# A gated convolution: transposes of the tokens-first step six pieces later, its features the third quarter of the row

### What is the reference?

```python
def short_conv_mixer(x, w_in, k, w_out):
    S = x.shape[1]
    b, c, u = jnp.split(x @ w_in, 3, axis=-1)
    u = c * u
    up = jnp.pad(u, ((0, 0), (CONV_W - 1, 0), (0, 0)))
    conv = sum(k[j] * up[:, CONV_W - 1 - j:CONV_W - 1 - j + S] for j in range(CONV_W))
    return (b * conv) @ w_out
```

### What does the change do?

The tokens-first step still runs first on TensorE, but it now computes the third quarter of the features: `CONV_ORDER` gives the order of the quarters on VectorE and ScalarE, and the weight columns are laid out to suit. Its eight transposes stand behind piece 9 of the convolution instead of behind piece 3. VectorE and ScalarE finish the steps in the order 1, 2, 0, 3. The last step's first `low` (piece 14) moves into step 0, between its taps and its multiplication by b; ScalarE's `o_high(0)` moves from step 1 to step 3, behind the `high` of piece 15.

```diff
+CONV_ORDER = (1, 2, 0, 3)
@@ TensorE
                         if p == w0 + 3:
                             pe.wait_ge(token_copied, 4 * conv_no(sub) + 4)
                             pe.wait_ge(token_cu_ready, 2 * conv_no(sub) + 2)
+                        if p == w0 + 9:
                             for e, rows in enumerate((cu_tok, b_tok)):
...
@@ ScalarE
                 def o_high(s):
-                    act.wait_ge(conv_ready, n0 + s + 1)
-                    nc.scalar.activation(oT_hi[:, 2 * s:2 * s + 2, :], z, ACT.Copy).then_inc(oT_high_done, 1)
+                    n = CONV_ORDER.index(s)
+                    act.wait_ge(conv_ready, n0 + n + 1)
+                    nc.scalar.activation(oT_hi[:, 2 * n:2 * n + 2, :], z, ACT.Copy).then_inc(oT_high_done, 1)
...
                     if s >= 2:
-                        act.wait_ge(cu_ready, n0 + s)
+                        act.wait_ge(cu_ready, n0 + s - 1)
...
                     high(p + 5)
                     high(p + 6)
-                    if s == 1:
+                    if s == CONV_STEPS - 1:
                         o_high(0)
@@ VectorE
-                for s in range(CONV_STEPS):
-                    p, n, banks = w0 + 3 * s, n0 + s, FIRST_BANKS[s % 2]
+                for i, s in enumerate(CONV_ORDER):
+                    p, n, banks = w0 + 3 * s, n0 + i, FIRST_BANKS[s % 2]
...
-                        low(p + 5)
+                        if s < CONV_STEPS - 1:
+                            low(p + 5)
...
-                            k = conv_kT[:, layer, j, 2 * s + e:2 * s + e + 1]
+                            k = conv_kT[:, layer, j, 2 * i + e:2 * i + e + 1]
...
+                    else:
+                        low(w0 + 3 * CONV_STEPS + 2)
                     dve.wait_ge(tap_done, taps + 2 * CONV_W)
                     nc.vector.tensor_tensor(z, z, b, ALU.mult).then_inc(conv_ready, 1)
...
-                    dve.wait_ge(oT_high_done, o0 + s + 1)
-                    nc.vector.tensor_tensor(oT_lo[:, 2 * s:2 * s + 2, :], z, oT_hi[:, 2 * s:2 * s + 2, :],
+                    dve.wait_ge(oT_high_done, o0 + i + 1)
+                    nc.vector.tensor_tensor(oT_lo[:, 2 * i:2 * i + 2, :], z, oT_hi[:, 2 * i:2 * i + 2, :],
@@ host layout
-                    stream[p + 3 * s + part] = columns(w["conv_w_in"][n], third * D + 256 * s, 256).reshape(P, PIECE)
+                    stream[p + 3 * s + part] = columns(w["conv_w_in"][n], third * D + 256 * CONV_ORDER.index(s), 256).reshape(P, PIECE)
```

### What did one profiled run look like?

The page is one execution under the profiler, slowest core; times in us unless marked ns, Lnnn a source line. Parts: engine busy times, 40 slices in busy tenths (PEclk is TensorE's granted clock), DMA queues, the critical chain, the costliest instruction groups (busy, mean ns, idle before and its releaser), DMA issues.

```text
span 2042.3 us, 36189 instructions
## 1 busy us (share of the span) xinstructions
PE 2023.8 (99%) x15052; PEld 1886.7 (92%) x15052; DVE 1202.8 (59%) x1327; ACT 965.0 (47%) x1164; POOL 26.5 (1%) x52
## 2 busy tenths in 40 slices
PE   7999999999999999999999999999999999999998
PEld 6999989998999999988998999998999899998998
DVE  5545766456455787766446555666446554676453
ACT  5344544345444656665344444545444434544442
POOL 0000000000000000000000000000000000000000
PEclk9999999999999999999999999999999999999999
DMA  8554546545544554436554655545554655555551
GB/s 321 204 188 165 213 172 226 200 181 205 207 185 165 207 168 164 159 131 222 200 196 148 244 185 185 206 145 185 206 185 165 227 185 192 194 194 193 206 185 62
DMA packets 56126, 386.60 MB, mean 189 GB/s; under 512 B 6608, under 2 KB 6992, under 8 KB 10960
## 3 DMA queue, kind: packets, MB, share of 16 engines
q1 hardware_dynamic: 52416, 372.59, 49.7%
q10 hardware_dynamic: 3600, 12.39, 1.8%
HBM read 383.91 MB, written 1.05 MB: 188 GB/s over the span
## 4 chain that ended last, share of the span: by engine, by line
PE 98%; issue 1%; ACT 0%; DVE 0%; DMA 0%; POOL 0%; DVEq 0%; POOLq 0%
PE ps L496 30%; PE ps L498 30%; PE ps L497 30%; PE ps L509 2%; PE ps L512 2%; PE ps L515 2%; PE ps L531 1%; PE ps L818 0%; PE ps L591 0%; PE ps L794 0%; PE ps L829 0%; PE ps L787 0%; DMA x<-x_in 0%; PE ps L836 0%; ACT w_high L1052 0%
## 5 line engine op out<-in xcount | busy, mean ns | idle before, releaser
L1424 DVE TENSOR_TENSOR w_low<-raw,w_high 128x2048 fp32r<-128x2048 f32 x352 | 804.2, 2290 | 317.5 <-ACT w_high L1052 317.5
L496 PE MATMUL ps<-xT_both,w_high 128*128 128x256 f32 x3040 | 846.4, 278 | 0.0
L498 PE MATMUL ps<-xT_both,w_low 128*128 128x256 f32 x3040 | 842.8, 277 | 0.0
L497 PE MATMUL ps<-xT_both,w_high 128*128 128x256 f32 x3040 | 842.7, 277 | 0.0
L1052 ACT ACTIVATE w_high<-raw 128x2048 fp32r<-128x2048 f32 x352 | 670.5, 1910 | 49.1 <-DMA raw<-stream 36.0
L497 PEld LDWEIGHTS ps<-xT_both,w_high 128*128 128x128 f32 x3040 | 572.7, 188 | 0.0
L496 PEld LDWEIGHTS ps<-xT_both,w_high 128*128 128x128 f32 x3040 | 570.8, 188 | 0.7
L498 PEld LDWEIGHTS ps<-xT_both,w_low 128*128 128x128 f32 x3040 | 570.7, 188 | 0.0
L1086 ACT ACTIVATE region<-ps 128x256 f32<-128x256 f32 x176 | 67.6, 384 | 666.7 <-PE ps L498 645.4
L496 PE MATMUL ps<-w_high,oT_hi 128*128 128x512 f32 (+1 forms) x896 | 337.6, 377 | 0.0
L498 PE MATMUL ps<-w_high,oT_lo 128*128 128x512 f32 (+1 forms) x896 | 335.6, 375 | 0.0
(11 more groups left out here) (151 smaller groups left out, 1100.6 us busy)
## 6 DMA issues: line engine op xcount, KB each, us to landing
raw<-stream SPq DMA_DIRECT2D x352, 1024.0 KB, 4.8
gain<-gains ACTq DMA_DIRECT2D x23, 512.0 KB, 5.0
x<-x_in SPq DMA_DIRECT2D x2, 512.0 KB, 6.1
gain<-gains SPq DMA_DIRECT2D x1, 512.0 KB, 5.2
region<-rope_in SPq DMA_DIRECT2D x1, 512.0 KB, 5.3
out<-x SPq DMA_DIRECT2D x1, 512.0 KB, 2.6
att_mask<-att_mask_in SPq DMA_DIRECT2D x1, 320.0 KB, 5.6
out<-x SPq DMA_DIRECT2D x1, 256.0 KB, 2.0
```

What stands on the lines that cost most here:

```text
L496: nc.tensor.matmul(acc, lh, rh, start=start, stop=False)
L497: nc.tensor.matmul(acc, lh, rl, start=False, stop=False)
L498: return nc.tensor.matmul(acc, ll, rh, start=False, stop=stop)
L1424: nc.vector.tensor_tensor(w_low[:, p % RING, :], raw[:, p % RAW, :], w_high[:, p % RING, :], ALU.subtract).then_inc(piece_split, 1)
```

### What were the times without the change?

| | |
|---|---|
| time, median of 3 runs | 2042.8 us |
| the profiled execution's own time | 2044.08 us |
| its span in the trace | 2042.3 us |
| TensorE matmul busy | 2023.8 us (99%) |
| VectorE busy | 1202.8 us (59%) |
| ScalarE busy | 965.0 us (47%) |
| granted TensorE clock, mean | 0.998 |
| HBM read | 383.91 MB, 188 GB/s over the span |

### Did it help?

About level: a run takes 0.13% less time than it did.

The kernel after takes 2040.7 us, the median of 20 runs (2040.04 to 2042.25), against 2043.68 us for the kernel before on the same chip (20 runs, 2042.37 to 2044.93). The ratio is 0.9987, with a 95% interval of 0.9981 to 0.9993: faster by 1.4 to 3.9 us, and outside the predicted range of 2041.6 to 2044.4. The runs of either kernel fall in two groups (after: 12 up to 2040.8 us and 8 from 2041.6 us; before: 10 up to 2043.4 us and 10 from 2044.0 us), so that a median depends on how many fall in each, and group against group the change is worth 2.4 to 2.6 us.

What follows compares the result with a forecast made beforehand. The prediction took TensorE to bound the kernel, in the convolutions too. With no matmul added or removed, transposes costing the same 0.87 us and no new wait, the sum was zero in both convolutions: 2042.8 us, range 2041.6 to 2044.4.

Steps and rivals of the forecast that it cites:

- the 0.2% to which the largest chance was given: Whole kernel: time within 0.2% of before, chance 0.93; faster by over 0.2% had 0.02, slower 0.05.
- That TensorE bounds the convolution and waits nowhere in it: Both convolutions: TensorE's largest waits, 8.1 and 2.5 us, lie at the start of the span, none in a convolution.
- The eight transposes cost 0.87 us and should cost the same behind piece 9: TensorE in the convolution: moving the eight transposes from piece 3 to piece 9 leaves their 0.87 us cost unchanged.
- Pieces 4 to 9 run 0.87 us earlier and everything after them stands where it stood: TensorE in the convolution: only pieces 4 to 9 shift, by 0.87 us; later work keeps its times, so gain is nothing.
- That step 0, the tokens-first one, now late on VectorE, causes no new wait: Convolution's end: step 0 ends about 266.2, step 3 about 273.5, projection needs all at 275.75; some 2 us slack left.
- The way to the other side: Step 0 queues on ScalarE or VectorE reaches the norm late; TensorE stalls 2 to 3 us per convolution: about 2047.5 us.

### Why was the prediction wrong?

The forecast was no change, 2042.8 us with a range of 2041.6 to 2044.4; measured were 2040.7 against 2043.68 before, 0.13% faster. That is within the 0.2% to which the largest chance was given, but the time lies below the range, because one step failed.

**The main cause: behind the transposes TensorE spends 4.5 ns more on every 256-column matmul, and the change puts six pieces ahead of them.** From one matmul to the next it is 113.4 ns ahead of the transposes and about 118 behind them. A piece of the weights has 48 such matmuls, so 6 x 48 x 4.5 ns = 1.3 us for a convolution, and the kernel has two. The stretch from piece 3 to the projection fell from 51.56 to 50.28 us in both. With the transposes alone put back behind piece 3, and all else as changed, the stretch was 51.56 us again and the time that of before (ratio 0.9999, 0.9990 to 1.0008). With them behind piece 6 it was 50.92 us, half way. And with the transposes left where the kernel before has them, but eight plain matmuls of 128 columns added right behind them, the stretch was 50.76 us: shorter than before in spite of eight more matmuls.

**That TensorE bounds the convolution and waits nowhere in it** was right: the list of its waits is the same before and after, with 8 us at the start as the largest.

**"The eight transposes cost 0.87 us and should cost the same behind piece 9"** was right for the transposes themselves: the chain shows 0.87 us for the eight in both places. It was wrong as their whole price. Behind piece 3 they also slowed eight pieces of 48 matmuls, 384 x 4.5 ns = 1.7 us, twice what they take themselves.

**"Pieces 4 to 9 run 0.87 us earlier and everything after them stands where it stood"** is the step that failed. The prediction took 5.6 us for the length of a piece wherever it stands, and so put the effect of the transposes on the pieces behind them at nothing. That length came from the end of piece 10 to the end of piece 11, both behind the transposes. The trace before held the other length as well: piece 3, ahead of the transposes, took 5.46 us (218.56 to 224.02), the pieces behind them 5.66. A busy share of 100% on both sides hid it. So pieces 10 and 11 and the projection did not stand where they stood: relative to the start of piece 3, the projection came 1.28 us earlier.

**That step 0, the tokens-first one, now late on VectorE, causes no new wait** was right. VectorE finished the last step at 272.05 and the projection asked for it at 274.64, a slack of 2.6 us where some 2 us were forecast.

**The way to the other side**, a stall at the projection or at the next transposes of x, did not come: no wait of that kind is in the trace.

Why the new order on VectorE and ScalarE is not the cause: it was still there when the transposes alone went back, and the gain was gone. Why the granted clock is not the cause: it is 1.00 in the stretches with 130 and with 135 matmuls in 15 us. Why it isn't merely the break in the stream: eight plain matmuls of 128 columns in the same place behind piece 3 left the pieces behind them at 113.3 ns after four matmuls, and the stretch at 51.19 us, 0.91 longer than without them, their own time. What stays open is what in TensorE holds the slower step, and what it is about the transposes that starts it: they differ from the plain matmuls in several ways at once (they transpose, the identity is one operand, and their operands are float32 where the others are fp32r), and no run takes these apart. The runs show how the slower step is entered and left, not what it is.

### What carries over to other kernels?

On an engine that is busy all the time, count instructions in equal stretches, ahead of and behind whatever interrupts the stream: the busy share doesn't show a step that is 4% longer. Price an interruption by what follows it too, and put it as late in a run of equal matmuls as its consumers allow. Where it can't move, try a few plain matmuls behind it: here eight of them, 0.93 us, bought back 1.7 us, and by these numbers that pays from an estimated 0.93 us / 4.5 ns = 200 or so following matmuls on.

### What did the runs show of the hardware?

- 256-column matmuls with a weight load each go at one of two steps, 113.4 or about 118 ns, at the same granted clock of 1.00 (2.4 GHz), and stay there for hundreds of matmuls: 384 behind the transposes before the change, 336 ahead of them after it.
- The Trainium skill, page "TensorE: Matmul & The Clock Gate", section "Back-to-back issue gap", gives N / 2.4 + 2.5 ns for an isolated matmul of N columns at the full clock and says that in a stream the spacing is set by weight load and matmul together. For 256 columns that is an estimate of 109 ns, below both steps measured here.
- Eight transposes put TensorE at the slower step wherever 256-column matmuls came right behind them, with the transposes behind piece 3, 6 or 9. Where six 512-column matmuls came in between, as at the start of step 0, it was open: with the same instructions the 60 matmuls of 256 columns that followed took 6.8 us, 113 ns each, in 3 of the 14 convolutions of the seven traces, and 7.07 us, 118 ns each, in the other 11; the kernel before has one of either. So which step holds depends on more than the order of the instructions.
- Eight plain matmuls of 128 columns did not start the slower step, and placed right behind the transposes they ended it after four more matmuls. Six matmuls of 256 columns with the operands' roles changed did not end it (stretch 52.27 us, 0.7 us more than before, their own time). Yet at the start of piece 3, where the last 84 matmuls of step 0, with the roles so changed, had gone at about 118 ns, the step was 113 ns within five matmuls in both convolutions of every run; no run takes apart what ended it there.
- The eight transposes stand 0.87 / 8 = 109 ns apart in the chain although only 128 columns move in each.
- The Trainium skill, page "TensorE: Matmul & The Clock Gate", section "LDWEIGHTS (loading the stationary operand)", gives P / 1.2 ns for P columns. For 128 columns that is an estimate of 107 ns. The trace's 109 ns is close to it, but no run here shows that the weight load sets the pace of the transposes.
